# A 23rd slot for expert weights: the mixer's constant tables share their place with an expert slice

### Which function is being tuned?

```python
h = rms_norm(x, norm_mix)
proj = h @ w_in                                  # 1024 x 4120
mix = concat(gdn_mixer(...), retention_mixer(...), mlstm_mixer(...))
x = x + mix @ w_out
x = x + hierarchical_moe(rms_norm(x, norm_ffn), ...)   # 32 experts, two per token
# an expert: (silu(tok @ gate) * (tok @ up)) @ down, 1024 x 256, 1024 x 256, 256 x 1024
```

### What was edited?

The tables that only the mixer needs and the decay rows come to lie side by side in `shapes`, behind the parts that are always needed (identity, `before`, `iota`: `NKEPT` columns). Together they are exactly one slot of 2048 columns, named C. `expert_slots` has C after K and before the ring's last four. In both layers an expert slice is loaded over the tables as soon as the mixer has read them last, which is `head_norm(7)`; so a `buffers_read(("on", 7), 1)` is added behind that. For layer two's mixer the tables (1792 columns; the decay rows are computed anew) are loaded again, behind the sixth mixer slice and a wait for the last slice of layer one in C. PE waits for that second landing before its first use of the tables in layer two. With 23 slots in the round the slices fall on other slots than before, and so do the ring's order in layer two and the place of the final gain. In layer one the load of the constants brings the same bytes as before.

```diff
-CONST = ["ident", "cum", "ncum", "nsuffix", "before", "headsum", "swap"]
+KEPT = ["ident", "before"]
+CONST = ["cum", "ncum", "nsuffix", "headsum", "swap"]
...
-NCONST = len(CONST) * P + T + 384 + 2 * T + COUNT + 8
+NKEPT = len(KEPT) * P + COUNT + 8
+NCONST = NKEPT + len(CONST) * P + T + 384 + 2 * T
+assert NCONST - NKEPT + T == SLOT
...
-    return ["N0", "N1"] + ring[0:8] + ["S0", "S1", "K2", "S3", "S2", "K"] + ring[8:12] + ["L", "X"]
+    return ["N0", "N1"] + ring[0:8] + ["S0", "S1", "K2", "S3", "S2", "K", "C"] + ring[8:12] + ["L", "X"]
...
-        plan.append((loads, wide[NMOE % len(wide)]))
+        plan.append((loads, wide[NMOE % len(wide)], last["C"][1]))
         ring = sorted(ring, key=lambda b: last[b][1])
-    return [loads for loads, _ in plan], plan[-1][1], last
+    return [loads for loads, _, _ in plan], plan[-1][1], last, [n for _, _, n in plan]
...
-        shapes = sb("shapes", [P, NCONST])
+        shapes = sb("shapes", [P, NKEPT + SLOT])
+        slot["C"] = shapes[:, NKEPT:NKEPT + SLOT]
...
-        rows = sb("rows", [P, T])
+        rows = shapes[:, NCONST:NCONST + T]
...
                     if l == 0 and i == 2:
-                        sync.dma_start(shapes[:, :], consts).then_inc(const_in, 16)
+                        sync.dma_start(shapes[:, 0:NCONST], consts).then_inc(const_in, 16)
+                    if l and i == 5:
+                        sync.wait_ge(moe_freed, table_free[l - 1])
+                        sync.dma_start(shapes[:, NKEPT:NCONST], consts[:, NKEPT:NCONST]).then_inc(const_in, 16)
...
+                pe.wait_ge(const_in, 16 * (l + 1))
                 pe.wait_ge(selin_ready, upto(l, selin_ready, 1))
...
                 head_norm(6, msq[:, 1, :])
                 head_norm(7, msq[:, 2, :])
+                buffers_read(("on", 7), 1)
                 pe.wait_ge(mix_ready, upto(l, mix_ready, 6))
```

More of the change, by code:

```diff
@@ L169, in trunk @@
 def trunk(nc, x_in, consts, level_masks, params, w_mix, router_w, e_gate, e_up, e_down, gain_final, out):
-    loads, gain_slot, last_use = load_plan()
+    loads, gain_slot, last_use, table_free = load_plan()
     bank_of, uses, per_layer = {}, [0] * 8, {}
@@ L246, in trunk @@
         nmore = sb("nmore", [P, QUADS], I32)
-        o = len(CONST) * P
-        cst = shapes[:, 0:o].rearrange("p (a b) -> p a b", b=P)
+        o = len(KEPT) * P
+        kept = shapes[:, 0:o].rearrange("p (a b) -> p a b", b=P)
+        iota = shapes[:, o:NKEPT]
+        o = NKEPT + len(CONST) * P
+        cst = shapes[:, NKEPT:o].rearrange("p (a b) -> p a b", b=P)
         maskc = shapes[:, o:o + T]
@@ L253, in trunk @@
         rot = shapes[:, o:o + 2 * T].rearrange("p (a b) -> p a b", b=T)
-        iota = shapes[:, o + 2 * T:NCONST]
         def c(name):
-            return cst[:, CONST.index(name), :]
+            return kept[:, KEPT.index(name), :] if name in KEPT else cst[:, CONST.index(name), :]
         def pv(l, name, i=0, n=1):
@@ L609, in _ @@
                         mm = pe.matmul(bank[64 * a:64 * a + 64, (p % 2) * T:(p % 2) * T + T],
-                                       cst[:, 0, r:r + 1].to_broadcast([P, 64]), rows[:, :], start=True, stop=True)
+                                       kept[:, 0, r:r + 1].to_broadcast([P, 64]), rows[:, :], start=True, stop=True)
                     if p % 2 or p == GP - 1:
@@ L625, in decay_rows @@
                         r = 2 * i + a
-                        mm = pe.matmul(bank[:, a * T:(a + 1) * T], cst[:, 0, r:r + 1].to_broadcast([P, P]), rows[:, :],
+                        mm = pe.matmul(bank[:, a * T:(a + 1) * T], kept[:, 0, r:r + 1].to_broadcast([P, P]), rows[:, :],
                                        start=True, stop=True)
@@ L799, in m_floors @@
                         r = 64 + 2 * p + a
-                        mm = pe.matmul(bank[64 * a:64 * a + 64, 0:T], cst[:, 0, r:r + 1].to_broadcast([P, 64]), rows[:, :],
+                        mm = pe.matmul(bank[64 * a:64 * a + 64, 0:T], kept[:, 0, r:r + 1].to_broadcast([P, 64]), rows[:, :],
                                        start=True, stop=True)
@@ L1493, in _ @@
                 dve.wait_ge(lvl_ready, 1)
-                idb = cst[:, 0, :].unsqueeze(1)
+                idb = kept[:, 0, :].unsqueeze(1)
                 for g in range(3):
@@ L1784 @@
     count = np.concatenate([np.arange(COUNT), CAP * np.arange(8)])
-    consts = np.concatenate([tiles[n].astype(np.float32) for n in CONST] + [maskc, dist, np.cos(ang), np.sin(ang),
-                            np.broadcast_to(count, (P, COUNT + 8))], 1).astype(np.float32)
+    tiles = {n: a.astype(np.float32) for n, a in tiles.items()}
+    consts = np.concatenate([tiles[n] for n in KEPT] + [np.broadcast_to(count, (P, COUNT + 8))] + [tiles[n] for n in CONST]
+                            + [maskc, dist, np.cos(ang), np.sin(ang)], 1).astype(np.float32)
     half_ = i % HD
```

### What does the profiler show before the change?

How to read it: one execution, slowest core, us unless ns; L and a number is a source line. 1 busy time by engine, 2 the same in 40 slices (tenths; PEclk the granted TensorE clock), 3 DMA queues, 4 the chain that set the end, 5 groups by cost and what they waited for, 6 DMA issues and landing times.

```text
span 879.0 us, 16734 instructions
## 1 busy us (share of the span) xinstructions
PE 811.4 (92%) x6636; PEld 575.0 (65%) x6636; DVE 310.0 (35%) x741; ACT 200.3 (23%) x427; POOL 2.9 (0%) x12
## 2 busy tenths in 40 slices
PE   5999799999999998699999998999999999999776
PEld 4877588788765654355578766988888555544433
DVE  3646431556331111011177462317555211211112
ACT  1242532342310000001113434314423100010002
POOL 1000000000000000000000000000000000000000
PEclk9999899999999999799999998999999999999898
DMA  9842153236689999999995131622277999999996
GB/s 361 328 161 94 59 199 138 85 113 257 284 318 420 421 420 421 419 422 421 419 416 199 54 138 50 240 97 96 97 287 295 420 419 421 421 420 421 421 421 243
DMA packets 36217, 249.03 MB, mean 283 GB/s; under 512 B 4016, under 2 KB 4528, under 8 KB 7088
## 3 DMA queue, kind: packets, MB, share of 16 engines
q1 hardware_dynamic: 35712, 247.30, 70.0%
q10 hardware_dynamic: 432, 0.71, 0.2%
HBM read 246.96 MB, written 1.05 MB: 282 GB/s over the span
## 4 chain that ended last, share of the span: by engine, by line
PE 70%; DMA 16%; DVE 6%; ACT 4%; issue 2%; SPq 1%; DVEq 0%; ACTq 0%; POOLq 0%
PE ps L528 17%; PE ps L974 11%; PE ps L944 6%; DMA work<-e_up 6%; PE ps L845 6%; PE ps L995 5%; PE ps L678 5%; DMA more_buf<-e_up 3%; DMA ring<-e_up 3%; PE ps L1007 3%; DMA ring<-e_down 3%; PE ps L1003 3%; PE ps L719 2%; ACT work L1132 1%; PE ps L690 1%
## 5 line engine op out<-in xcount | busy, mean ns | idle before, releaser
L528 PE MATMUL ps<-hT,ring 128*128 128x256 f32 x800 | 178.1, 381 | 3.4 <-DVEq L1323 3.4
L528 PEld LDWEIGHTS ps<-hT,ring 128*128 128x128 f32 x800 | 150.6, 190 | 27.2 <-DVEq L1323 5.2
L974 PE MATMUL ps<-ring,hT 128*32 128x256 f32 x1408 | 84.1, 384 | 6.6 <-DMA ring<-e_up 3.6
L944 PEld LDWEIGHTS ps<-work,xn 128*128 128x128 f32 x640 | 75.3, 197 | 10.4 <-issue 8.4
L944 PE MATMUL ps<-work,xn 128*128 128x128 f32 x640 | 79.2, 284 | 1.9 <-DVE work L1680 1.9
L974 PEld LDWEIGHTS ps<-ring,hT 128*32 128x32 f32 x1408 | 43.0, 110 | 43.3 <-issue 10.1
L845 PE MATMUL ps<-xn,ring 128*128 128x256 f32 x256 | 57.3, 381 | 0.0
L845 PEld LDWEIGHTS ps<-xn,ring 128*128 128x128 f32 x256 | 48.4, 190 | 6.9 <-issue 0.3
L1680 DVE TENSOR_TENSOR work<-shapes,sel 128x128 f32<-128x128 f32 x40 | 9.9, 289 | 111.3 <-PE ps L981 111.0
L1697 DVE TENSOR_TENSOR hT<-ps,pars 128x512 f32<-128x512 f32 x40 | 27.7, 692 | 51.0 <-PE ps L944 51.0
L1749 DVE COPY hT<-ps 128x512 f32<-128x512 f32 x18 | 12.5, 692 | 89.1 <-PE ps L995 89.1
(11 more groups left out here) (293 smaller groups left out, 920.3 us busy)
## 6 DMA issues: line engine op xcount, KB each, us to landing
ring<-e_gate SPq DMA_DIRECT2D x44, 1024.0 KB, 26.2
ring<-e_up SPq DMA_DIRECT2D x36, 1024.0 KB, 14.6
ring<-w_mix SPq DMA_DIRECT2D x34, 1024.0 KB, 5.6
ring<-e_down SPq DMA_DIRECT2D x28, 1024.0 KB, 27.4
work<-e_down SPq DMA_DIRECT2D x24, 1024.0 KB, 18.0
work<-e_gate SPq DMA_DIRECT2D x12, 1024.0 KB, 12.1
work<-e_up SPq DMA_DIRECT2D x12, 1024.0 KB, 28.1
more_buf<-e_down SPq DMA_DIRECT2D x8, 1024.0 KB, 17.1
```

Source lines behind the costliest of these rows:

```text
L528: mm = pe.matmul(bank[:, ct * T:(ct + 1) * T], w[:, k, ct * P:(ct + 1) * P], hT3[:, k, :], start=(k == 0), stop=(k == KD - 1))
L944: mm = pe.matmul(ps[:, 4 + 3 * half_, kk * P:(kk + 1) * P], xn3[:, j, k * P:(k + 1) * P], Psel[:, j, :], start=(j == 0), stop=(j == TT - 1))
L974: mm = pe.matmul(ps[32 * e:32 * e + 32, 5 + m, 0:DE], hq[:, k, 32 * e:32 * e + 32], w[:, c0:c0 + DE], start=(k == 0), stop=(k == KD - 1), ...
```

### How fast was the old version?

| | |
|---|---|
| median of three executions | 877.9 us (876.03 to 880.57) |
| the profiled execution | 880.8 us, span of its records 879.0 us |
| PE busy, weight loads of PE busy | 811.4 us (92%), 575.0 us (65%) |
| DVE, ACT, POOL busy | 310.0, 200.3, 2.9 us |
| DMA | 249.03 MB, mean 283 GB/s |
| layer one: mixer, experts | 0 to about 244 us, 244 to 442 us |
| layer two: mixer, experts | 442 to about 674 us, 674 to 873 us |

### What happened to the run time?

New time over old: 0.9944, so faster.

| | before | changed |
|---|---|---|
| median, 16 executions each | 879.02 us (875.64 to 881.94) | 873.90 us (870.22 to 878.18) |
| ratio | | 0.9944, 95% interval 0.9927 to 0.9962 |
| the profiled execution | 880.8 us, span 879.0 us | 870.2 us, span 868.4 us |
| mean granted clock in the profiled execution | 0.975 | 0.985 |

The forecast was 873.7 us. Against the 16 executions of before the change is worth 5.1 us (0.56%), where the sum said 4.2 us (0.48%). It came out on the faster side of the 0.5% by a hair, and its interval reaches to both sides of it. That 873.90 us lies only 0.2 us from the forecast is in part luck: the forecast counted down from the 877.9 us of three executions, and from the 879.02 us of sixteen the same sum gives 874.8 us.

The account below looks back on a forecast made before the run. The prediction took the slice stream behind its last gap to bound the expert halves. Per layer, -2.49 us for the slice and +0.4 us for the wait, reload 0, gave -4.2 us: 877.9 to 873.7 us, range 870.8 to 878.9 us.

Parts of the forecast that it names:

- What bounds the kernel: Expert halves: the slice stream paces PE, 2.49 us per slice; one more slice landed before the last gap brings later landings forward.
- The 23rd slice: Before each layer's experts: its load fits into idle DMA time, and every landing behind the gap comes 2.49 us earlier.
- PE as a whole moves with it: Layer one, 369 to 442 us: the PE-bound piece starts earlier by as much as the landings, layer one -2.5 us.
- The added wait: At the projection behind head_norm(7): PE waits uncovered for the matmul just ahead, 0.4 us a layer, +0.8 us, 0 to 2.
- The reload: Layer two's mixer: tables land near 450 us, needed at 476.5 us, some 26 us of cover; cost 0, 2.2 us if uncovered.
- The sum: Both layers together: 2 x (-2.49 + 0.4) = -4.2 us, median from 877.9 us to 873.7 us.
- B: Rival: PE's clock stays low on layer one's PE-bound piece, up to 5 us, and layer two's end, +1.2 us: 879.9 us; chance 0.12.
- C: Rival: PE's clock is up in layer two's tail, saving 0.6 us in the gather and 0.9 in matmuls: 872.2 us; chance 0.12.
- A: Rival: the extra slice gains nothing behind the gap and only the wait remains, +0.8 us: 878.7 us; chance 0.10.
- D: Rival: the wait at the projection costs nothing, -5.0 us, 872.9 us; chance 0.11 together with the page's slower stream.
- The chances: Whole kernel, 0.5% edge at 873.5 us: faster 0.43, no change 0.51, slower (above 882.3 us) 0.06.

Follow-up runs that it names:

- c_late: Changed kernel with GpSimd's bounded count, but C given up with the projection's first bank and loaded with the ring's four, no own wait: 873.13 us, ratio to before 0.9936.
- wait_late: Changed kernel with GpSimd's bounded count, but PE's added wait and C's load moved behind the projection's sixth row block: 873.26 us, ratio to before 0.9937.
- wait_only: Kernel before with only PE's wait for the bank of head_norm(7) added, plus GpSimd's bounded count, still 22 slots: 878.27 us, ratio to before 0.9981.
- as_changed: Changed kernel plus GpSimd's edit alone, which loads the count of further rounds with a bound: 873.29 us, ratio to before 0.9931.
- as_changed_again: The changed kernel with GpSimd's bounded count, run once more in a later series: 872.60 us, ratio to before 0.9916.
- slots22: Changed kernel with GpSimd's bounded count, without slot N1, so 22 slots but still C, its wait and its reload: 879.52 us, ratio to before 0.9995.
- reload_first: Changed kernel with GpSimd's bounded count, the tables' reload put ahead of layer two's first mixer slice: 873.40 us, ratio to before 0.9926.

### Why was the prediction right, point by point?

- **What bounds the kernel.** Right. The unit of the gain is the slice behind the last gap; 21, 22 and 23 slots show it.
- **The 23rd slice.** Right in both layers: 2.49 us predicted, 2.56 and 2.64 us measured. The stream moves at 418 to 421 GB/s in the strip of after too. The prediction set against it the HBM limit of about 358 GB/s per core of the Trainium skill ("DMA: Bandwidth & Descriptors", Specifications), by which a slot would be worth an estimated 2.93 us. It read that row too widely: the row works the figure out as a stack's 716 GB/s divided by two cores, and this kernel runs on one core, whose trace goes beyond such a share. The steps between 21, 22 and 23 slots (2.3 to 2.6 us) are nearer to 2.49. It fitted into the idle time as worked out, and c_late shows that even the narrower place would have done.
- **PE as a whole moves with it.** Right: from the last waited-for slice of layer one to layer two's first matmul there are 73.54 us after 73.43, although PE's one wait for the stream in that piece was 0.36 us before; it is gone now.
- **The added wait.** Right: 0.4 us a layer taken, 0.39 measured by wait_late and c_late, 0.33 by wait_only. It was not hidden by the router's wait for DVE. The sign that the prediction named for it, 0.3 to 0.5 us of idle time in brackets, is not in the profile; only the starts show it.
- **The reload.** Right: 26 us of cover predicted and found, and no cost for twice the bytes.
- **The sum.** -4.2 us, which lies in the interval of the medians of 16 (-5.1 us, -6.4 to -3.3) and of as_changed (-6.5 us, -8.5 to -3.5), but not in that of as_changed_again (-7.8 us, -9.7 to -5.0), in whose series wait_only too came out 2.9 us under what its wait should have given. The terms hold in the records; what came on top of them is not settled. The candidate is PE's clock, with GpSimd's edit beside it in the two later figures. I put it among the rivals, B and C, as chance to either side, and wrote that the change takes waits away, which should not lower the clock. I did not draw the conclusion that it should raise it. In the executions of before the clock is low for 46 to 47 us; of as_changed for 35 us (10 executions), of the changed kernel's own 16 for 36 us, and of the two kernels with C in one layer for 42 and 43 us. slots22, with every other part of the change, has 46 us, so it is the 23rd slot that this goes with. What it is worth is not settled: over the 62 executions of before beside the three series and the 32 of the changed kernel, each taken about the mean of its own kernel, 1 us more of low clock goes with 0.23 us more of time, with which the 12 us would be some 2.8 us; within before alone it is 0.15, some 1.8 us, within the changed kernel alone 0.29, some 3.5 us. That is a correlation between executions and no experiment; none was tried that held the clock up by other means.
- **Rivals.** A (the slice brings nothing) fell with the first distance. B (a stretch of low clock on the PE-bound piece) happened in small: the gather behind layer one's last waited-for slice took 4.42 us after and 3.84 before, 0.6 us more. The whole piece came out only 0.11 us longer, in part because the 0.36 us wait at its end was gone. C was seen in the profiled execution: the tail's gather took 3.84 us and not 4.44, its matmuls 1.54 us and not 1.93. D (the wait costs nothing) is refuted by the 0.39 us.
- **The chances.** A result of 0.56% was on the edge that the prediction named; 0.51 for no change and 0.43 for faster were fair for the sum. On which side of the edge it fell is chance.

### What carries over to other kernels?

Where a stream of loads runs without a gap, count what lies behind its last gap: a buffer more is worth one load time there if it can be filled ahead of the gap, whichever of the three tried it is, and at what moment ahead of it made no difference at the two places tried, 27 and 19 us ahead. Memory that is idle in the bound stage can serve as such a buffer if what it held is cheap to load again where the stream has slack; the price is the load and the wait that guards it, and a release that rides on a wait that is there already (c_late) saves the latter. To judge half a per cent where the clock of TensorE makes executions of one kernel differ by one, compare distances between two events of the same stage, and not ends of profiles.

### What did the runs show that I had not expected?

- The distance between the two events in layer one repeats to 0.15 us in most kernels with the same slots (116.73 to 116.88 us in seven profiles of eight with 23 slots in both layers; the eighth has 117.44; in layer two all eight lie from 176.67 to 177.03 us), while the totals of one kernel scatter by 8 us.
- From 22 slots to 23, a slot more in one layer goes with 4 to 6 us less of low clock, each against before in its own series, and one in both layers with 12 us less; from 21 to 22 in both it is under 3 us, so it isn't a fixed amount per slot. In the profiled execution of the changed kernel the clock is low for (1 - 0.985) / 0.5 x 868.4 = 26 us, in before's for (1 - 0.975) / 0.5 x 879.0 = 44 us.
- The stretch from layer two's first matmul to its `head_norm` is 206.4 or 207.5 us in thirteen of the fourteen profiles (205.8 us in reload_first, where it starts late by the wait for its slice), with nothing between. What differs between the two is not settled.
